# Up units of a transformer layer: the two products with the high weights as one of 512 columns

**Trace summary.** One profiled execution on the slowest core, in us unless ns is written; L12 is line 12 of the kernel. 1 busy time (PEld: TensorE's weight loads), 2 busy tenths in 40 slices (PEclk: granted clock), 3 DMA queues, 4 the chain that ended last, 5 costly groups with the idle time before them and its releaser, 6 DMA issues.

```text
span 595.9 us, 8717 instructions; the slowest of 8 cores (593.2 to 596.5 us)
## 1 busy us (share of the span) xinstructions
PE 584.6 (98%) x3508; PEld 519.6 (87%) x3508; DVE 370.2 (62%) x539; ACT 309.1 (52%) x507; POOL 35.0 (6%) x83
## 2 busy tenths in 40 slices
PE   8999999999999999999999999999999999999996
PEld 7878898888888888889988999988999998998994
DVE  4666863845755588677756866647754645545524
ACT  5676651454556437677664854535645445345322
POOL 0004010000000000010002100000001000000001
PEclk9999999999999999999999999999999999999999
DMA  8998526423333432233886492552795676675501
GB/s 220 302 312 206 162 75 134 105 76 85 102 115 82 115 97 70 72 95 117 228 250 199 150 288 90 177 141 71 200 268 168 196 203 167 190 210 167 142 0 70
DMA packets 26743, 91.14 MB, mean 153 GB/s; under 512 B 7984, under 2 KB 9008, under 8 KB 19920
## 3 DMA queue, kind: packets, MB, share of 16 engines
q1 hardware_dynamic: 26704, 90.60, 53.4%
HBM read 89.54 MB, written 1.05 MB: 152 GB/s over the span
## 4 chain that ended last, share of the span: by engine, by line
PE 92%; DMA 4%; SPq 2%; DVE 1%; ACT 1%; issue 0%; POOL 0%; DVEq 0%; POOLq 0%; ACTq 0%
PE banks L156 27%; PE banks L158 27%; PE banks L157 27%; PE banks L1536 4%; DMA x_row<-in_x 4%; PE banks L1526 2%; PE banks L1516 2%; PE banks L1517 2%; PE banks L1493 1%; SPq L464 1%; PE banks L1673 0%; SPq L461 0%; ACT x_row L649 0%; SPq L452 0%; PE banks L1758 0%
## 5 line engine op out<-in xcount | busy, mean ns | idle before, releaser
L1284 DVE TENSOR_TENSOR ring_lo<-raws,ring_hi 128x2048 fp32r<-128x2048 f32 x52 | 117.6, 2288 | 34.6 <-ACT ring_hi L763 34.6
L156 PE MATMUL banks<-w_lo,x_hi 128*128 128x512 f32 x256 | 102.0, 398 | 1.5 <-DVE x_lo L1017 1.0
L763 ACT ACTIVATE ring_hi<-raws 128x2048 fp32r<-128x2048 f32 x52 | 97.9, 1914 | 6.8 <-DMA raws<-in_stream 4.5
L158 PE MATMUL banks<-w_hi,x_lo 128*128 128x512 f32 x256 | 99.9, 390 | 0.0
L157 PE MATMUL banks<-w_hi,x_hi 128*128 128x512 f32 x256 | 99.7, 390 | 0.0
L158 PE MATMUL banks<-hT_hi,ring_lo 128*128 128x256 f32 x304 | 86.0, 283 | 0.0
L156 PE MATMUL banks<-hT_lo,ring_hi 128*128 128x256 f32 x304 | 86.0, 283 | 0.0
L157 PE MATMUL banks<-hT_hi,ring_hi 128*128 128x256 f32 x304 | 86.0, 283 | 0.0
L156 PEld LDWEIGHTS banks<-hT_lo,ring_hi 128*128 128x128 f32 x304 | 58.3, 192 | 0.5
L157 PEld LDWEIGHTS banks<-hT_hi,ring_hi 128*128 128x128 f32 x304 | 58.3, 192 | 0.5
L156 PEld LDWEIGHTS banks<-w_lo,x_hi 128*128 128x128 f32 x256 | 48.1, 188 | 11.7 <-DVE x_lo L1017 1.4
(11 more groups left out here) (219 smaller groups left out, 1148.5 us busy)
## 6 DMA issues: line engine op xcount, KB each, us to landing
raws<-in_stream SPq DMA_DIRECT2D x52, 1024.0 KB, 6.5
x_row<-in_x SPq DMA_DIRECT2D x16, 512.0 KB, 6.0
x_raw<-in_xT SPq DMA_DIRECT2D x14, 512.0 KB, 4.2
keys_raw<-in_w_in SPq DMA_DIRECT2D x12, 512.0 KB, 9.9
keys_raw<-in_w_in SPq DMA_DIRECT2D x8, 256.0 KB, 7.5
own_raw<-in_own_xT SPq DMA_DIRECT2D x4, 288.0 KB, 13.0
x_raw<-in_xT SPq DMA_DIRECT2D x4, 256.0 KB, 7.3
own_rows<-in_own_x SPq DMA_DIRECT2D x1, 1024.0 KB, 9.3
```

Of the source, the lines that this page charges most:

```text
L156: pe.matmul(out, w_hi, x_lo, start=start, stop=False)
L158: return pe.matmul(out, w_lo, x_hi, start=False, stop=stop)
L763: act.activation(ring_hi[ring_slot(j)], raws[raw_slot(j)], ACT.Copy).then_inc(ring_hi_done, 1)
L1284: dve.tensor_tensor(ring_lo[ring_slot(j)], raws[raw_slot(j)], f32(ring_hi[ring_slot(j)]), ALU.subtract).then_inc(ring_lo_done, 1)
```

**Old kernel.**

| what | value |
|---|---|
| time, median of 3 (lowest, highest) | 600.2 us (597.64, 676.15) |
| profiled execution: its own time, its span | 598.68 us, 596.5 us on the slowest core |
| TensorE busy, share of the span | 98% |
| VectorE, ScalarE busy | 62%, 52% |
| TensorE in the chain that ended last | 92% |
| matmul of 256 columns in an up unit, one record | 283 ns |
| matmul of 512 columns in a down unit, one record | 389 to 391 ns |
| the load of the own rows (1 MB) | issued at 284.2 us, landed 8.0 us later |
| TensorE's waits from 250 us on | 0.9 us and 0.7 us, no others |

**Computes.**

```python
# per layer, x: 2048 x 1024, float32
h = rmsnorm(x, norm_mix_pre); proj = h @ w_in               # q, k, v, u
o_attn = differential_attention(rope(q), rope(k), v)        # 4 heads, causal, sub-norm
o_pool = multiscale_pool(u)
x = x + rmsnorm(concat(o_attn, o_pool) @ w_out, norm_mix_post)
h = rmsnorm(x, norm_cross_pre); m = rmsnorm(mem, norm_mem)  # mem: 256 x 1024
cq = h @ w_cq; ck, cv = split(m @ w_ckv)
co = softmax(cq ck^T / 16) cv                               # 4 heads
x = x + rmsnorm(co @ w_co, norm_cross_post)
h = rmsnorm(x, norm_mlp_pre)
z = square(relu(h @ w_up)) @ w_down                         # 1024 -> 4096 -> 1024
x = x + rmsnorm(z, norm_mlp_post)
```

**Change tried.** In the up units the high weights are used once for both halves of h: `hT` holds the high and the low half of each block side by side, and one matmul of 512 columns gives both products in a whole PSUM bank; the low weights by the high half stay a matmul of 256 columns, added to the first half of the bank. An up unit thus fills two banks. ScalarE copies the high halves out (`up_part`), VectorE adds the low halves to them (`up_sum`), and one VectorE operation does the ReLU and the square; the ReLU on ScalarE goes. Up unit 0, whose sum is complete in PSUM, is copied and not added. The place of `hT` covers that of `x_own` before, so `x_own` moves, and its load is issued behind the transposes of the attention's output (`oT_mm`) and the load of unit 8.

```diff
--- before.py
+++ after.py
@@ -286,21 +286,22 @@
         probs = place("probs", VALUES, 2048, 2, D)
         cqT_hi = place("cqT_hi", VALUES, 4096, KD, TOK, dtype=F32R)
         cqT_lo = place("cqT_lo", VALUES, 6144, KD, TOK, dtype=F32R)
-        hT_hi = place("hT_hi", SIDE, 7680, KD, TOK, dtype=F32R)
-        hT_lo = place("hT_lo", SIDE, 11776, KD, TOK, dtype=F32R)
+        hT = place("hT", SIDE, 9728, KD, 2, TOK, dtype=F32R)
+        hT_hi, hT_lo = hT[:, :, 0], hT[:, :, 1]
         coT_hi, coT_lo = hT_hi, hT_lo
         pT_hi = place("pT_hi", SIDE, 0, KD, TOK, dtype=F32R)
         pT_lo = place("pT_lo", SIDE, 2048, KD, TOK, dtype=F32R)
         gain_cross_post = place("gain_cross_post", SIDE, 6144, D)
         gain_mlp_post = place("gain_mlp_post", KEYS, 2048, D)
-        x_own = place("x_own", SIDE, 9728, 2, D)
+        x_own = place("x_own", SIDE, 7680, 2, D)
         z_mix = place("z_mix", SIDE, 0, 2, D)
         z_own = place("z_own", KEYS, 0, 2, D)
         act_hi = [place(f"act_hi{s}", VALUES, 4096 + 1024 * s, 2, TOK, dtype=F32R) for s in range(4)]
         act_lo = [place(f"act_lo{s}", VALUES, 4096 + 1024 * s + 512, 2, TOK, dtype=F32R) for s in range(4)]
-        relu = [place(f"relu{s}", VALUES, BANK * s, BANK) for s in range(2)]
+        up_part = [place(f"up_part{s}", VALUES, BANK * s, 2, TOK) for s in range(2)]
+        up_sum = [place(f"up_sum{s}", VALUES, 2560 + BANK * s, 2, TOK) for s in range(2)]
         up_rows = place("up_rows", VALUES, 2048, BANK)
-        squared = [place(f"squared{s}", VALUES, 1024 + BANK * s, BANK) for s in range(2)]
+        squared = [place(f"squared{s}", VALUES, 1024 + BANK * s, 2, TOK) for s in range(2)]
 
         mask_then_gain = sb("mask_then_gain", [P, D])
         mask = gain_mix_post = mask_then_gain[:]
@@ -379,7 +380,8 @@
         pT_mm, pT_hi_done, pT_lo_done = sem("pT_mm"), sem("pT_hi_done"), sem("pT_lo_done")
         coT_mm, coT_hi_done, coT_lo_done = sem("coT_mm"), sem("coT_hi_done"), sem("coT_lo_done")
         up_rows_mm, up_rows_copied = sem("up_rows_mm"), sem("up_rows_copied")
-        relu_done, sq_done, act_hi_done, act_lo_done = (sem("relu_done"), sem("sq_done"), sem("act_hi_done"),
+        up_copied, summed = sem("up_copied"), sem("summed")
+        sq_done, act_hi_done, act_lo_done = ( sem("sq_done"), sem("act_hi_done"),
                                                         sem("act_lo_done"))
         power_done = sem("power_done")
         stored = sem("stored")
@@ -402,12 +404,17 @@
 
 
         WIDE_BANK = {"mix": (0, 4), "co": (6, 0), "down": (2, 4)}
-        TALL_BANK = {"ck": (2, 2, 2, 0), "cv": (6, 7, 4, 5), "cq": (4, 5, 6, 7), "up": (0, 1, 6, 7)}
+        TALL_BANK = {"ck": (2, 2, 2, 0), "cv": (6, 7, 4, 5), "cq": (4, 5, 6, 7)}
+        UP_BANKS = (0, 6)
         XT_BANK = (((2, 3), (0, 1)), ((2, 3), (4, 5, 6, 7)))
         OT_BANK = (2, 3)
         UP_ROWS_BANK = 2
         PT_BANK = ((6, 7), (0, 1))
         COT_BANK = (2, 3, 4, 5)
+
+        def up_banks(n):
+
+            return ps[:, UP_BANKS[n % 2]:UP_BANKS[n % 2] + 2]
 
         def tall_bank(kind, n):
             return ps[:, TALL_BANK[kind][n % 4]]
@@ -548,15 +555,16 @@
 
                 for j in range(5):
                     unit_load(j)
-                sp.wait_ge(scores_mm, TOTAL_CHUNKS)
-                sp.dma_start(x_own, a["own_x"].rearrange("(t p) n -> p t n", p=P)).then_inc(x_own_in, 16)
                 sp.wait_ge(shift_done, len(ROWS))
                 sp.dma_start(gain_mix_post, a["norm_mix_post"].partition_broadcast(P)).then_inc(post_gain_in, 16)
                 for j in range(5, 8):
                     unit_load(j)
                 sp.wait_ge(value_mm, len(VALUE_STEPS))
                 sp.dma_start(gain_cross_post, a["norm_cross_post"].partition_broadcast(P)).then_inc(cross_gain_in, 16)
-                for j in range(8, AT["up", 0]):
+                unit_load(8)
+                sp.wait_ge(oT_mm, 2)
+                sp.dma_start(x_own, a["own_x"].rearrange("(t p) n -> p t n", p=P)).then_inc(x_own_in, 16)
+                for j in range(9, AT["up", 0]):
                     unit_load(j)
                 sp.wait_ge(step_mm, AT["cv", 2] + 1)
                 sp.dma_start(gain_mlp_post, a["norm_mlp_post"].partition_broadcast(P)).then_inc(mlp_gain_in, 16)
@@ -980,9 +988,13 @@
                     kind, n = STEPS[s]
                     if kind == "up":
                         act.wait_ge(step_mm, s + 1)
-                        if n >= 2:
-                            act.wait_ge(sq_done, n - 1)
-                        act.activation(relu[n % 2], tall_bank("up", n), ACT.Relu).then_inc(relu_done, 1)
+                        if n >= 3:
+                            act.wait_ge(summed, n - 2)
+                        if n == 0:
+                            act.activation(up_sum[0], up_banks(0)[:, 0].rearrange("p (d s) -> p d s", d=2), ACT.Copy
+                                           ).then_inc(up_copied, 1)
+                        else:
+                            act.activation(up_part[n % 2], up_banks(n)[:, :, :TOK], ACT.Copy).then_inc(up_copied, 1)
                         act.wait_ge(sq_done, n + 1)
                         if n >= 4:
                             act.wait_ge(step_mm, AT["down", n - 4] + 1)
@@ -1418,13 +1430,18 @@
                 for s in range(AT["up", 0], len(STEPS)):
                     kind, n = STEPS[s]
                     if kind == "up":
-                        dve.wait_ge(relu_done, n + 1)
+                        dve.wait_ge(up_copied, n + 1)
                         if n >= 2:
                             dve.wait_ge(act_lo_done, n - 1)
-                        dve.tensor_tensor(squared[n % 2], relu[n % 2], tall_bank("up", n), ALU.mult).then_inc(sq_done, 1)
+                        if n:
+                            dve.tensor_tensor(up_sum[n % 2], up_banks(n)[:, :, TOK:], up_part[n % 2], ALU.add
+                                              ).then_inc(summed, 1)
+                            dve.wait_ge(summed, n)
+                        dve.scalar_tensor_tensor(squared[n % 2], up_sum[n % 2], 0.0, up_sum[n % 2], ALU.max, ALU.mult
+                                                 ).then_inc(sq_done, 1)
                         dve.wait_ge(act_hi_done, n + 1)
-                        dve.tensor_tensor(act_lo[n % 4], squared[n % 2].rearrange("p (d s) -> p d s", d=2),
-                                          f32(act_hi[n % 4]), ALU.subtract).then_inc(act_lo_done, 1)
+                        dve.tensor_tensor(act_lo[n % 4], squared[n % 2], f32(act_hi[n % 4]), ALU.subtract
+                                          ).then_inc(act_lo_done, 1)
                     if s == AT["up", 0]:
                         low(AT["up", 2])
                     if s + RING < len(STEPS):
@@ -1623,15 +1640,13 @@
                     pe.wait_ge(ring_lo_done, s + 1)
                     return (w.rearrange("p (k n) -> p k n", k=blocks) for w in (ring_hi[ring_slot(s)], ring_lo[ring_slot(s)]))
 
-                def tall(kind, n, x_hi, x_lo, amid={}):
+                def tall(kind, n, x_hi, x_lo):
 
 
                     hi, lo = unit(AT[kind, n], KD)
                     for i in range(2):
                         cols = slice(i * P, (i + 1) * P)
                         for k in range(KD):
-                            if (i, k) in amid:
-                                amid[i, k]()
                             last = product(pe, tall_bank(kind, n)[:, i * TOK:(i + 1) * TOK], hi[:, k, cols], lo[:, k, cols],
                                            x_hi[:, k], x_lo[:, k], start=(k == 0), stop=(k == KD - 1))
                     last.then_inc(step_mm, 1)
@@ -1798,8 +1813,22 @@
                     pe.wait_ge(up_rows_copied, 1)
                     for i in range(2):
                         for r in range(2):
-                            last = pe.transpose(tall_bank("up", 0)[:, i * TOK + r * P:i * TOK + (r + 1) * P],
+                            last = pe.transpose(up_banks(0)[:, 0, i * TOK + r * P:i * TOK + (r + 1) * P],
                                                 up_rows[:, r * TOK + i * P:r * TOK + (i + 1) * P], ident[:])
+                    last.then_inc(step_mm, 1)
+
+                def up(n):
+
+
+                    hi, lo = unit(AT["up", n], KD)
+                    for i in range(2):
+                        cols = slice(i * P, (i + 1) * P)
+                        for k in range(KD):
+                            if n == 1 and (i, k) == (0, KD // 2):
+                                up_rows_transpose()
+                            pe.matmul(up_banks(n)[:, i], hi[:, k, cols], hT[:, k], start=(k == 0), stop=False)
+                            last = pe.matmul(up_banks(n)[:, i, :TOK], lo[:, k, cols], hT_hi[:, k], start=False,
+                                             stop=(k == KD - 1))
                     last.then_inc(step_mm, 1)
 
                 up_rows_of(0)
@@ -1809,9 +1838,11 @@
```

(8 more changed lines are left out.)

**Predicted.** TensorE's matmul starts were taken as the bound: 12.7 ns saved 16 times in each of 15 up units, 3.0 us in all, with added work and late load hidden. Expected 596.5 us, 592.5 to 600.5; no starting time was stated.

**After the run.** The edit hardly moved the run time (-0.29%).

The changed kernel takes 596.63 us (median), the kernel before 598.6 us in the same comparison. The ratio is 0.9971, with a 95% interval of 0.9962 to 0.998: about 1.7 us are gained, and the interval of that is 1.2 to 2.3 us (0.0029, 0.0020 and 0.0038 of 598.6 us).

What follows compares the result with a forecast made beforehand.

Steps and rivals of the forecast that it cites:

- TensorE bounds the MLP, and only its starts count: Up and down units: matmuls start one behind the other, waiting for almost nothing; the overlapping 283 and 390 ns records don't count.
- the rates of uniform streams: 15 up units: two 256s at 239.6 ns become one 512 at 226.9 ns, saving 12.7 ns each, 3.0 us in all.
- The added work of VectorE is hidden, even at the end: Up units: an addition of about 0.69 us stays hidden; last low half near 583.2 us, TensorE busy to 583.6.
- The late load of the own rows costs nothing: Load after the transposes near 307.65 us: lands near 317 us, before VectorE's first use at 317.73, with slack.
- The feared end at 603 us: Rival: load shares weight queue, lands near 325 us, delays cross stage; last unit's chain shows; about 603 us, no separate chance.

**Why the forecast held, and why the gain was little more than half of its sum.**

The time itself came out as forecast: 596.63 us, where 596.5 us and a change within 2% were expected. That the two lie 0.13 us apart is luck. The forecast took 3.0 us off without saying from what; 596.5 us fits a start of 599.5 us, while the kernel before then measured 598.6 us, and 3.0 us less is 595.6 us. The start was too high and the gain too large, and the two errors nearly cancel.

**TensorE bounds the MLP, and only its starts count.** This held. The changed kernel's matmuls wait for nothing there. The whole gain lies in the up units: one takes 5.640 us instead of 5.753 us, and 15 x 0.113 us is 1.70 us, where the stretch from the first cross score to the last down product became 1.67 us shorter and the kernel 0.29% faster.

**The sum took the rates of uniform streams.** It set one matmul of 512 columns at 226.9 ns and two of 256 at 239.6 ns, and so a gain of 12.7 ns for each of 240 products, 3.0 us. The source of the gain was right: the two rates differ by 107 ns for 256 columns, so, if a column costs the same in both, each matmul carries some 13 ns beside its columns, and one matmul fewer saves these. But the change also sets 512 and 256 in turn, and there one of each takes 353 ns, not 346.7. This is the step that failed, and the main cause of the measured outcome: 13 ns a product are saved, 6.6 ns are given back, and the order alone takes about half of the expected 3.0 us: the stretch became 1.67 us shorter instead of 3.14 us. With the same matmuls sorted, all 16 of 512 columns ahead of the 16 of 256, an up unit took 5.539 us and the kernel 0.9946 of the time before (0.9926 to 0.9967): the stretch was 3.14 us shorter than before, close to the forecast sum.

**What makes the turn dear.** It is not the place of the operands, nor that neighbours share no weights: sorted, the same operands ran at 226 and 119 ns. Nor is it that the short product adds to the half of a bank that the long one has just written: with the short products going to another bank, lengths in turn still took 353.3 ns a pair. Two long and two short in turn took about 348 ns for one of each, and an up unit with the down unit behind it 11.013 us against 11.007 us sorted and 11.107 us one and one. So it is not each change of length that is paid for either; single ones in turn are. The clock is no part of it: from 450 to 550 us the granted clock is 1.00 of full speed, the level of 2.4 GHz, before, after and in the sorted order. The windows of the three, in this order (busy us and instructions of TensorE, its weight loads, VectorE, ScalarE and GpSimd, then granted clock, DMA share, GB/s):

```profile
450.00:550.00 100.00, 100.00 (x646) 91.52 (x645) 51.88 (x37) 44.65 (x41) 1.89 (x6) 1.00 0.65 189
450.00:550.00 100.00, 100.00 (x506) 84.67 (x505) 59.12 (x45) 45.69 (x42) 1.90 (x6) 1.00 0.58 189
450.00:550.00 100.00, 100.00 (x510) 85.60 (x509) 60.06 (x46) 46.59 (x41) 1.90 (x6) 1.00 0.56 189
```

What happens within TensorE between a single long and a single short matmul stays open; no run here shows it. The starts, read to the nanosecond, only show a pattern that repeats every three pairs: 236 + 113, 233 + 117, 241 + 120 ns. One candidate was not tested, the weight load that each matmul has of its own. These are two of them in the last up unit of the changed kernel, for a 512 and for the 256 behind it:

```profile
573.21 0.19 PEld L1829 LDWEIGHTS banks<-hT,ring_hi 128*128 128x128 f32 x1
573.32 0.19 PEld L1830 LDWEIGHTS banks<-hT,ring_lo 128*128 128x128 f32 x1
```

The load for a 512 starts with the 256 ahead of it and is recorded at 0.19 us, longer than the 0.11 to 0.12 us to the next start. But in an unbroken run of 256s the same loads follow each other at 0.12 us, and nothing extra is paid there; so the load alone does not explain it.

The Trainium skill, page "TensorE: Matmul & The Clock Gate", section "Back-to-back issue gap", says that the spacing of matmuls in a stream is set by the weight load and the matmul together. No run here separates the two. The same section of the Trainium skill gives some 131 ns for 512 columns in a sustained stream. That does not hold for the fp32r matmuls of this case, which start 227 ns apart in an unbroken run. For one alone, the same section of the Trainium skill gives N/2.4 + 2.5 ns; by that a pair of 256 made one would save an estimated 2.5 ns. Here it saved 13 ns in sorted order.

**The added work of VectorE is hidden, even at the end.** This held. The extra addition takes 0.69 us in each up unit, and in the last one the chain of copy, addition, square and split ends 0.47 us ahead of the first product behind the wait for it (582.25 against 582.72 us). The forecast had it at 583.2 against 583.6 us. The margin is small: by these numbers one more operation of 0.69 us in that chain would make TensorE wait.

**The late load of the own rows costs nothing.** This held. The load lands at 316.0 us; the operation of VectorE that stands behind the wait for it starts at 318.48 us and is released by another engine. With the new place and the late load alone, and the up units as before, the kernel took 598.85 against 598.46 us, ratio 0.9994 (0.9975 to 1.0013), and no stretch changed by more than 0.02 us. The feared end at 603 us, through a load that lands at 325 us, did not come up.

**What to carry to other kernels.**

A sum from starts is good only for the order in which the starts were seen: 3.0 us came out as 3.14 us in sorted order and as 1.67 us in turn. Where a change mixes lengths, price the mixture, not the two streams. When long and short matmuls of one accumulation can be sorted, sort them, or set them two and two: here sorting gave 1.5 us more from the same instructions. And where the cores reach a stage at times that scatter by microseconds, compare the length of the stage on all cores: here its spread over the cores was at most 0.05 us, and it settles in one execution what the whole time shows only in many.

**What the runs showed of the hardware.**

A 512 and a 256 column matmul one and one in turn take 353 ns, sorted 346.2 ns (5.539 us / 16), two and two about 348 ns, all at a granted clock of 1.00. Neighbours with the same weights gain nothing by it as the program stands: it loads weights for every matmul (3,268 loads for 3,268 matmuls, 3,508 for 3,508 before). The up units before used the high weights twice running, and their starts stood 120 ns apart like those of sorted products that never share theirs. Two matmuls of 256 columns made one of 512 save 13 ns (2 x 120 - 227 ns; in sorted order 3.14 us for 240 of them). If a column costs the same in both, this is what a matmul of either length takes beside its columns; other lengths were not compared.
